# Prompt attention of a hybrid trunk layer: eight heads in turn, or two groups of four

**Profile.** How to read it: one execution, slowest core, us unless ns; L and a number is a source line. 1 busy time by engine, 2 the same in 40 slices (tenths; PEclk the granted TensorE clock), 3 DMA queues, 4 the chain that set the end, 5 groups by cost and what they waited for, 6 DMA issues and landing times.

```text
span 3938.1 us, 43481 instructions
## 1 busy us (share of the span) xinstructions
PE 3077.0 (78%) x13880; PEld 1767.5 (45%) x13880; DVE 2881.0 (73%) x6001; ACT 1407.9 (36%) x4049; POOL 1526.3 (39%) x1323
## 2 busy tenths in 40 slices
PE   7999977878777877787778777877787778776556
PEld 4655645445453545354525353635363536352112
DVE  2221458779869885988598869886978697768775
ACT  2211133524433443344333524362426242623223
POOL 1333133434434433443344434432444244325554
PEclk9999988898888879987998898989878988798779
DMA  7234379999999999998999999999999999999998
GB/s 265 103 112 165 109 294 395 425 381 366 399 421 382 397 360 404 369 412 357 411 389 388 412 419 358 402 426 415 365 375 405 406 371 377 396 377 400 427 427 367
DMA packets 242153, 1420.37 MB, mean 361 GB/s; under 512 B 27763, under 2 KB 53107, under 8 KB 94454
## 3 DMA queue, kind: packets, MB, share of 16 engines
q0 software_dynamic: 170784, 1223.91, 76.2%
q1 hardware_dynamic: 60070, 175.98, 11.6%
q10 hardware_dynamic: 11072, 17.70, 1.3%
HBM read 1384.57 MB, written 34.17 MB: 360 GB/s over the span
## 4 chain that ended last, share of the span: by engine, by line
PE 30%; DVE 29%; DMA 12%; ACT 8%; issue 6%; POOL 1%; DVEq 0%; POOLq 0%; PEldq 0%; ACTq 0%
DVE ex_rows L1610 12%; PE mx_ps L1596 11%; DMA ex_rows<-experts,mx_expert 6%; PE mx_ps L1261 4%; DMA mx_fac<-w_q 3%; DVE mx_acc L1620 3%; DMA mx_ex<-w_out 2%; PE mx_ps L1037 2%; PE mx_ps L1044 1%; PE mx_ps L1244 1%; PE mx_ps L1001 1%; ACT L1566 1%; DMA mx_xs<-w_q 1%; PE mx_ps L1040 1%; POOL ex_rows L1555 1%
## 5 line engine op out<-in xcount | busy, mean ns | idle before, releaser
L1555 POOL DMA_INDIRECT ex_rows<-experts,mx_expert x1152 | 1397.7, 1213 | 2029.2 <-PE mx_ps L1596 1210.1
L1596 PE MATMUL mx_ps<-ex_rows,ex_diag 128*128 128x512 f32 x2740 | 1494.0, 692 | 390.4 <-ACT ex_diag L1576 380.4
L1610 DVE CUSTOM_DVE_ANT_0 ex_rows<-ex_rows,mx_acc 128x1024 f32<-128x1024 f32 x1152 | 1371.3, 1222 | 141.0 <-DMA ex_rows<-experts,mx_expert 124.9
L1596 PEld LDWEIGHTS mx_ps<-ex_rows,ex_diag 128*128 128x128 f32 x2740 | 562.6, 218 | 1153.3 <-issue 1145.9
L1566 ACT ACTIVATE ex_coef<-ex_coef 128x1 f32<-128x1 f32 x1152 | 213.5, 200 | 1426.3 <-DVE ex_coef L1610 1423.4
L1620 DVE SCALAR_TENSOR_TENSOR mx_acc<-ex_rows,ex_coef,mx_acc 128x1024 f32<-128x1024 f32 x467 | 599.2, 1283 | 90.7 <-ACT ex_coef L1569 80.2
L1419 PE MATMUL mx_ps<-pj_w,pj_hT 128*128 128x432 f32 x768 | 294.1, 541 | 5.7 <-ACT mx_acc L1432 4.7
L1569 ACT ACTIVATE ex_coef<-ex_coef,mx_gate 128x1 f32<-128x1 f32 x1152 | 284.0, 285 | 10.8
L1576 ACT ACTIVATE ex_diag<-cn_ident,ex_coef 128x128 f32<-128x128 f32 x685 | 255.5, 394 | 10.9
L1419 PEld LDWEIGHTS mx_ps<-pj_w,pj_hT 128*128 128x128 f32 x768 | 147.3, 195 | 139.0 <-issue 136.2
L1566 ACT ACT_TABLE_LOAD x130 | 166.8, 1283 | 13.6 <-DVE ex_coef L1610 10.4
(11 more groups left out here) (316 smaller groups left out, 3945.6 us busy)
## 6 DMA issues: line engine op xcount, KB each, us to landing
mx_fac<-w_q SPq DMA_DIRECT2D x54, 512.0 KB, 11.6
mx_ex<-w_out SPq DMA_DIRECT2D x36, 512.0 KB, 9.4
mx_ex<-w_q SPq DMA_DIRECT2D x36, 512.0 KB, 13.7
ex_rows<-experts,mx_expert POOLq DMA_INDIRECT x1152, 10.8
mx_p_cur<-w_q SPq DMA_DIRECT2D x27, 512.0 KB, 13.1
mx_xs<-w_q SPq DMA_DIRECT2D x27, 512.0 KB, 14.0
proj_rows<-mx_acc ACTq DMA_DIRECT2D x48, 216.0 KB, 1.9
mx_fac<-w_out SPq DMA_DIRECT2D x18, 512.0 KB, 13.4
```

What stands on the lines that cost most here:

```text
L1555: pool.indirect_dma_start(rows[:, g % RING, :], None, A["experts"], bass.IndirectOffsetOnAxis(expert[:, t % 2, s:s + 1], 0))\
L1596: last = pe.matmul(bank(6 + c), diag[:, diags.due(t, n) % DIAGS, :], up[:, r, c * 512:(c + 1) * 512], start=n == 0, stop=n == len(on_pe(t) ...
L1610: dve.tensor_tensor_reduce(out=down[:, r, :], in0=down[:, r, :], in1=tn[:, :], scale=1.0, scalar=0.0, op0=ALU.mult, op1=ALU.add, accum_out ...
```

**Starting point.**

| | us |
|---|---|
| time, median of 3 runs (lowest to highest) | 3946.0 (3922.67 to 3954.18) |
| span of the profiled execution | 3938.1 |
| TensorE busy in it | 3077.0 (78%) |
| VectorE busy | 2881.0 (73%) |
| ScalarE busy | 1407.9 (36%) |
| GpSimd busy | 1526.3 (39%) |

**Computes.**

```python
def sink_attend(s, v, sinks, valid, out_spec):
    s = s.astype(jnp.float32)
    if valid is not None:
        s = jnp.where(valid, s, -jnp.inf)
    sink = sinks.astype(jnp.float32).reshape(A_KV_HEADS, A_GROUP, 1, 1)
    m = jnp.maximum(jnp.max(s, axis=-1, keepdims=True), sink)
    pr = jnp.exp(s - m)
    denom = jnp.sum(pr, axis=-1, keepdims=True) + jnp.exp(sink - m)
    return jnp.einsum(out_spec, pr / denom, v.astype(jnp.float32))
# (the queries were scaled before; afterwards each head is normed and the result goes to w_out)

def peer_block(t, ...):
    ...                                      # 128 experts of each token: indices and gates
    u = jnp.take(down, expert, axis=0)
    act = jax.nn.gelu(jnp.einsum('thed,td->the', u, t), approximate=False)
    vv = jnp.take(up, expert, axis=0)
    return jnp.einsum('the,thed->td', gate * act, vv)
```

**Modification.** For prompt tiles, the scores of four heads go into two adjacent banks, and there are two such groups. VectorE adds the mask, scales and takes the maximum (with the sink) in one instruction per head, all eight heads in a row, and negates the eight maxima at once. ScalarE then takes all eight exponentials and the sink's in a row. TensorE transposes the two groups, ScalarE copies each transposed group in one instruction, and the products with the values follow. The marks of the rows are now called at other places; how many rows belong to a mark stays as it was. VectorE calls mark 28 ahead of its wait for the gate, 29 and 30 ahead of the two groups, and 31 to 37 together behind the maxima. Buffers move: the scores take the whole of `pqk`, the transposed ones `arT` and `bk`. The sample tile keeps its heads in turn, with the fused instruction.

```diff
 # ScalarE, prompt tiles (before: the loop over heads, which the sample keeps)
-            for h in range(HEADS):
-                d = h % 2
-                slots.upto(29 + h)
-                act.wait_ge(max_ready.sem, max_ready.due(t, h + 1))
-                act.activation(m["sc"][d], m["sc"][d], ACT.Exp, bias=ast[:, 2, h:h + 1],
-                               scale=SCALE, accum_out=ast[:, 3, h:h + 1]).then_inc(pr_ready.sem, 1)
-                act.wait_ge(prT_out.sem, prT_out.due(t, h + 1))
-                act.activation(m["prT"][d], bank(m["prT_bank"][d])[:, 0:width],
-                               ACT.Copy).then_inc(prT_ready.sem, 1)
-            slots.upto(37)
-            act.wait_ge(sink_in.sem, sink_in.due(t, 1))
-            act.activation(ast[:, 4, :], ast[:, 4, :], ACT.Exp).then_inc(sink_exp.sem, 1)
+                slots.upto(30)
+                act.wait_ge(max_ready.sem, max_ready.due(t, 1))
+                for h in range(HEADS):
+                    ins = act.activation(m["sc"][:, h, :], m["sc"][:, h, :], ACT.Exp, bias=ast[:, 2, h:h + 1],
+                                         accum_out=ast[:, 3, h:h + 1])
+                    if h % 4 == 3:
+                        ins.then_inc(pr_ready.sem, 1)
+                act.wait_ge(sink_in.sem, sink_in.due(t, 1))
+                act.activation(ast[:, 4, :], ast[:, 4, :], ACT.Exp).then_inc(sink_exp.sem, 1)
+                for g in range(2):
+                    slots.upto(32 + 2 * g)
+                    act.wait_ge(prT_out.sem, prT_out.due(t, g + 1))
+                    act.activation(m["prT"][g], banks(m["prT_bank"][g], 2), ACT.Copy).then_inc(prT_ready.sem, 1)
 # VectorE
+            slots.upto(28)
             dve.wait_ge(gate_out.sem, gate_out.due(t, 1))
             dve.tensor_tensor(cat[:, 0:RW], y[:, :], bank(2), ALU.mult).then_inc(y_done.sem, 1)
 
             dve.wait_ge(mask_in.sem, mask_in.due(t, 16))
-            for h in range(HEADS):
-                d = h % 2
-                slots.upto(29 + h)
-                dve.wait_ge(sc_out.sem, sc_out.due(t, h + 1))
-                if h >= 2:
-
-                    dve.wait_ge(prT_out.sem, prT_out.due(t, h - 1))
-                link(dve.tensor_tensor(m["sc"][d], bank(m["sc_bank"][d])[:, 0:width],
-                                       m["amask"], ALU.add))
-                link(dve.tensor_reduce(ast[:, 0, h:h + 1], m["sc"][d], AX.X, ALU.max))
-                link(dve.tensor_scalar(ast[:, 1, h:h + 1], ast[:, 0, h:h + 1], SCALE, bc[:, SINK + h:SINK + h + 1],
-                                       ALU.mult, ALU.max))
-                dve.tensor_scalar(ast[:, 2, h:h + 1], ast[:, 1, h:h + 1], -1.0, None, ALU.mult)\
-                   .then_inc(max_ready.sem, 1)
+            def masked(dst, src, h):
+
+                return dve.tensor_tensor_reduce(out=dst, in0=src, in1=m["amask"], scale=SCALE,
+                                                scalar=bc[:, SINK + h:SINK + h + 1], op0=ALU.add, op1=ALU.max,
+                                                accum_out=ast[:, 1, h:h + 1])
...
+                for g in range(2):
+                    slots.upto(29 + g)
+                    dve.wait_ge(sc_out.sem, sc_out.due(t, g + 1))
+                    for h in range(4 * g, 4 * g + 4):
+                        at = (h % 4) * width
+                        last = masked(m["sc"][:, h, :], banks(m["sc_bank"][g], 2)[:, at:at + width], h)
+                link(last)
+                dve.tensor_scalar(ast[:, 2, :], ast[:, 1, :], -1.0, None, ALU.mult).then_inc(max_ready.sem, 1)
+            dve.tensor_tensor(ast[:, 4, :], B(SINK, HEADS), ast[:, 1, :], ALU.subtract).then_inc(sink_in.sem, 1)
             slots.upto(37)
-            dve.tensor_tensor(ast[:, 4, :], B(SINK, HEADS), ast[:, 1, :], ALU.subtract).then_inc(sink_in.sem, 1)
             dve.wait_ge(sink_exp.sem, sink_exp.due(t, 1))
...
 # TensorE, prompt tiles
+            def score_group(g):
+                for n in range(4):
+                    last = pe.matmul(ps[:, m["sc_bank"][g] + n // 2, (n % 2) * width:(n % 2 + 1) * width],
+                                     qT[half(g), n, :], m["keyT"][half(g), :], start=True, stop=True)
                 last.then_inc(sc_out.sem, 1)
...
+                score_group(0)
+                pe.wait_ge(y_done.sem, y_done.due(t, 1))
+                score_group(1)
+                for g in range(2):
+                    slots.upto(31 + g)
+                    pe.wait_ge(pr_ready.sem, pr_ready.due(t, g + 1))
+                    for n in range(8):
+                        last = pe.transpose(ps[:, m["prT_bank"][g] + n // 4, (n % 4) * P:(n % 4 + 1) * P],
+                                            m["sc"][:, 4 * g + n // 2, (n % 2) * P:(n % 2 + 1) * P], ident[:, :])
+                    last.then_inc(prT_out.sem, 1)
+                for g in range(2):
+                    slots.upto(33 + 2 * g)
+                    pe.wait_ge(prT_ready.sem, prT_ready.due(t, g + 1))
+                    for h in range(4 * g, 4 * g + 4):
+                        for n in range(nk):
+                            at = ((h % 4) * nk + n) * P
+                            last = pe.matmul(ps[:, m["o_bank"], h * HD:(h + 1) * HD], m["prT"][g][:, at:at + P],
+                                             m["kv"][:, n, P + g * HD:P + (g + 1) * HD], start=n == 0, stop=n == nk - 1)
+                    last.then_inc(o_out.sem, 1)
 # buffers and banks of the prompt tiles
-                "kv": part(bkT, 2 * P, (2, 256)), "amask": part(bkT, 0, (2 * P,)), "keyT": part(pqk, 8 * P, (2 * P,)),
-                "sc": two(pqk, 4 * P), "prT": two(pqk, 0),
-                "kt_bank": 4, "sc_bank": [5, 2], "prT_bank": [3, 4], "o_bank": 1, "y_banks": (0, 3),
+                "kv": part(bkT, 2 * P, (2, 256)), "amask": part(bkT, 0, (2 * P,)), "keyT": part(pqb, 0, (2 * P,)),
+                "sc": part(pqk, 0, (HEADS, 2 * P)), "prT": [part(arT, 0, (D,)), part(bk, 0, (D,))],
+                "kt_bank": 5, "sc_bank": [4, 2], "prT_bank": [4, 2], "o_bank": 1, "y_banks": (0, 3),
```

More of the change, by code:

```diff
@@ L49 @@
 W0_ROW, A0_ROW, KK_ROW = 32, 64, 96
-DVE_LINKS = 53
-DVE_LINKS_SAMPLE = 62
+DVE_LINKS = 30
+DVE_LINKS_SAMPLE = 46
 ROUTE_LINKS = 37
@@ L591, in mix_and_route @@
         qkT_ready = flag("qkT_ready")
[L592 to L597, removed]
+        sc_out = flag("sc_out", 2, HEADS)
+        max_ready = flag("max_ready", 1, HEADS)
+        pr_ready = flag("pr_ready", 2, HEADS)
+        prT_out = flag("prT_out", 2, HEADS)
+        prT_ready = flag("prT_ready", 2, HEADS)
+        o_out = flag("o_out", 2, HEADS)
         sink_in = flag("sink_in")
@@ L764, in mix_scalar @@
-            slots.upto(37)
-            act.wait_ge(sink_in.sem, sink_in.due(t, 1))
-            act.activation(ast[:, 4, :], ast[:, 4, :], ACT.Exp).then_inc(sink_exp.sem, 1)
+            if sample:
+                for h in range(HEADS):
+                    d = h % 2
+                    slots.upto(29 + h)
+                    act.wait_ge(max_ready.sem, max_ready.due(t, h + 1))
+                    act.activation(m["sc"][d], m["sc"][d], ACT.Exp, bias=ast[:, 2, h:h + 1],
+                                   accum_out=ast[:, 3, h:h + 1]).then_inc(pr_ready.sem, 1)
+                    act.wait_ge(prT_out.sem, prT_out.due(t, h + 1))
+                    act.activation(m["prT"][d], bank(m["prT_bank"][d])[:, 0:width],
+                                   ACT.Copy).then_inc(prT_ready.sem, 1)
+                slots.upto(37)
+                act.wait_ge(sink_in.sem, sink_in.due(t, 1))
+                act.activation(ast[:, 4, :], ast[:, 4, :], ACT.Exp).then_inc(sink_exp.sem, 1)
+            else:
+                slots.upto(30)
+                act.wait_ge(max_ready.sem, max_ready.due(t, 1))
+                for h in range(HEADS):
+                    ins = act.activation(m["sc"][:, h, :], m["sc"][:, h, :], ACT.Exp, bias=ast[:, 2, h:h + 1],
+                                         accum_out=ast[:, 3, h:h + 1])
+                    if h % 4 == 3:
+                        ins.then_inc(pr_ready.sem, 1)
+                act.wait_ge(sink_in.sem, sink_in.due(t, 1))
+                act.activation(ast[:, 4, :], ast[:, 4, :], ACT.Exp).then_inc(sink_exp.sem, 1)
+                for g in range(2):
+                    slots.upto(32 + 2 * g)
+                    act.wait_ge(prT_out.sem, prT_out.due(t, g + 1))
+                    act.activation(m["prT"][g], banks(m["prT_bank"][g], 2), ACT.Copy).then_inc(prT_ready.sem, 1)
@@ new lines, in mix_vector @@
+            if sample:
+                for h in range(HEADS):
+                    d = h % 2
+                    dve.wait_ge(sc_out.sem, sc_out.due(t, h + 1))
+                    if h >= 2:
+                        dve.wait_ge(prT_out.sem, prT_out.due(t, h - 1))
+                    link(masked(m["sc"][d], bank(m["sc_bank"][d])[:, 0:width], h))
+                    dve.tensor_scalar(ast[:, 2, h:h + 1], ast[:, 1, h:h + 1], -1.0, None, ALU.mult)\
```

(34 more changed lines are left out.)

**Effect.** Change in run time: -0.77%.

The changed kernel took 3916.93 us (median of 8 runs, 3904.03 to 3934.56), the kernel before 3945.74 us beside it (8 runs, 3922.67 to 3963.36): a ratio of 0.9923, 95% interval 0.9897 to 0.9949, so 20 to 41 us faster, 0.8%.

A forecast was written before the change was run, and what follows sets the result against it. Attention was taken as held by head-by-head handing over and, close behind, by row supply. Saving 13 us less 6 given back is 7 us a tile, 56 over eight tiles: 3946 to 3890 us, between 3825 and 3955.

The forecast's parts named there:

- "within 1%" class: Whole kernel: time within 1% of before, chance 0.33; faster by over 1% had 0.57, slower by over 1% 0.10.
- the same rows and weights must still come: Attention and next stage: DMA at 405 GB/s is already full use, so about half the saving is given back.
- the 6: Next stage, waiting for weights on shared DMA engines: 6 us a tile given back, about half of the saving.
- 13 us a tile: Saving on the path before anything is given back: 10 us of handing over and 3 us of gate wait.
- handing over between the engines: Attention, engines taking turns per head: fewer table loads and one pass over the scores save 10 us a tile.
- gate wait: VectorE's wait for the gate, 4.7 us at most, filled by a group of rows: 3 us a tile saved.
- the 7 us of the forecast: Net gain a tile, 13 less 6 us; 56 us over eight prompt tiles.
- The rival that was feared: VectorE runs seven marks' rows in one burst, drains the ring, weights come later: 3 us lost a tile, 3970 us.

The follow-up runs named there:

- the run beside it: The changed kernel, itself unaltered, run again beside the kernel before on one chip with every run's clock recorded: 3915.92 us (10 runs), ratio 0.9925.

**Why the prediction was right, and which term was off.**

**The cause of the outcome.** The change takes 9.1 us a tile off: 4.6 by filling VectorE's wait for the gate with rows, 3.4 in the attention and 1.1 in the output projection. The query stage behind them, in which TensorE multiplies 16 weight blocks that arrive while it runs, gives 6.2 us back (55.0 to 61.2 us), because there TensorE waits for weights from DMA engines that are full all the way: 66 MB a tile over these stages, at 413 GB/s before and 419 after. Less than 3 us a tile are kept, some 21 us over eight prompt tiles, of the 29 us measured (3945.74 to 3916.93); the rest goes with the granted clock, and by it the 21 us are uncertain too: at a clock of 0.877 two sets of runs put the gain at 12 and 21 us. The query stage's part is shown by taking bytes away: with 4.2 MB a tile less of query weights and the same matmuls the kernel before took 3885.8 and the changed one 3820.1 us, a gain of 66 us, the query stages nearly alike (48.9 and 49.8 us), and no wait for weights left in them.

**What was right.** The time forecast was 3890 us, within 3825 to 3955; the measured 3917 lies in the range, though by its size (0.8%) in the "within 1%" class that had a chance of 0.33, and not in the likeliest. That the same rows and weights must still come, at a DMA share already full, and that the next stage's weights would wait for it, is what happened. The forecast put 6 us a tile on it, and the query stage grew by 6.2. That the two agree so well is luck: the 6 was half of 13 by choice and wasn't counted from bytes. The Trainium skill, page "DMA: Bandwidth & Descriptors", section "Issuing engines are not separate DMA queues", says that transfers run on the same 16 DMA engines and interleave whichever engine started them. This case's trace agrees: with rows from GpSimd's queue landing later, the weights of the sync engine's queue took longer, the median from issue to landing of those into one buffer rising from 13.7 to 19.1 us (buffer and source, number of transfers, KB each, median us; before, then after):

```profile
mx_ex<-w_q SPq DMA_DIRECT2D x36, 512.0 KB, 13.7
```

```profile
mx_ex<-w_q SPq DMA_DIRECT2D x36, 512.0 KB, 19.1
```

The same page of the Trainium skill, section "Specifications", states a ceiling of 435 GB/s. No stage here ran above it; the highest reached 428.

**The term that was off.** The forecast took 13 us a tile away ahead of the give-back: 10 us of handing over between the engines and 3 us of gate wait. The gate wait gave more, 4.6 us. The handing over gave 3.4 us in the attention and 1.1 behind it. The work did go: ScalarE's busy time in one tile's attention fell from 45 to 23 us, three table loads were left of 18, and VectorE shed 5.0 us of work and 4.6 us of waiting for ScalarE, about the 10 us counted. That wait came once, behind the eighth head, and not from head to head as the forecast had it. But the forecast took all that comes back to come back in the next stage, and 5.3 us came back inside the attention: VectorE's dot products there waited 9.7 us for gathered rows, where they had waited 4.4. VectorE was at work or waiting for nearly all of the stage in both kernels, so its longer wait for rows went straight into the stage's length. With 13 replaced by 9.1 and 6 by 6.2, the forecast's sum gives 23 us over eight tiles. It also took the attention's 405 GB/s for full use; after the change the same stage ran at 424. An estimate by these figures shows how little there was to gain: 66.1 MB at 428 GB/s, the highest rate of a stage here, take 154 us, so of the 160.0 us before at most some 6 us a tile could go while the same bytes land in these stages, less than the 7 us of the forecast.

**The rival that was feared.** That VectorE's burst would drain the ring of rows and hold back the weights came true as a mechanism: its waits for rows rose from 125 to 218 us in the whole run. It didn't turn the sign. The grouped attention alone, without the rows ahead of the gate, has the burst too; it took 3932 us, a ratio of 0.996 (0.992 to 1.000), and not the 3970 us of a loss of 3 us a tile.

**What the two parts are worth.** The rows ahead of the gate alone took 3917.5 us, ratio 0.991 (0.988 to 0.995), by time as much as the whole change (0.992); grouped attention alone 0.996. That looks as if the parts didn't add up, but the intervals are as wide as the difference. At a clock of 0.877 the gate's rows alone lie 18 us below the kernel before, the attention alone 6 and both 21 in the run beside it; by stages the gate's rows alone kept 1.6 us a tile, the attention alone 0.6 and the two together 2.7. What is kept adds up within the noise, and the rows ahead of the gate, one added line, are most of it.

**What stays open.** The gate's rows alone gained more by time (21 to 48 us) than their stages show (13 us). Its runs also had the higher mean clock, 0.880 against 0.873; whether the change brings that about isn't shown: in the pair with fewer weight bytes the changed kernel had the lower clock. Why VectorE waits longer for rows in the attention is open as well: the full DMA engines and the burst of seven marks' rows would both do it, taking bytes of the query weights away left that stage as it was (55.7 and 55.9 us), and a version that spreads the burst over the attention wasn't tried.

**What to carry to other kernels.**

Where the DMA engines have a share of 1.00 over a stretch, count the bytes that must land in it before counting the engines' savings: bytes over the highest rate seen is about the least that the stretch can take (here 154 us, of 160 before and 157 after), and a stage made shorter than its bytes moves the remainder into the next one's waits. Look for the return not at the engine that was relieved but at the next transfer that something waits for. To test it, take bytes away and leave the matmuls' shapes alone, and compare the change with and without that room.

**What was not expected of the hardware.**

**The spread of the runs goes with the granted clock.** Executions of the kernel before ran from 3915.65 us at a mean clock of 0.887 to 3972.24 us at 0.864, along a line of 27 us for each 0.01 (24 runs on one chip): more than the change is worth. The trace shows one place: two tiles of one profiled execution, the same instructions, in stretches of 6 us. First one tile, where the clock fell to the lower of its two levels (0.50 of 2.4 GHz, 1.2 GHz), then another, where it stayed at the upper:

```profile
1752.00:1758.00 6.00, 4.59 (x40) 4.43 (x40) 4.71 (x6) 2.63 (x7) 1.56 (x2) 1.00 1.03 430
1758.00:1764.00 6.00, 3.47 (x20) 2.32 (x18) 5.89 (x7) 1.07 (x5) 2.89 (x3) 1.00 0.95 370
1764.00:1770.00 6.00, 4.71 (x28) 4.38 (x28) 5.32 (x8) 1.07 (x5) 2.87 (x2) 0.66 0.99 412
1770.00:1776.00 6.00, 6.00 (x24) 5.24 (x24) 1.26 (x2) 0.60 (x1) 0.00 (x0) 0.50 0.64 269
1776.00:1782.00 6.00, 6.00 (x52) 3.74 (x51) 3.15 (x5) 0.79 (x3) 0.51 (x1) 0.50 0.00 0
...
2146.00:2152.00 6.00, 6.00 (x43) 5.04 (x44) 5.49 (x7) 1.68 (x5) 0.00 (x0) 1.00 1.00 425
2152.00:2158.00 6.00, 2.18 (x23) 1.99 (x23) 5.90 (x8) 1.07 (x5) 4.85 (x4) 1.00 0.92 343
2158.00:2164.00 6.00, 6.00 (x44) 4.62 (x40) 4.67 (x8) 1.67 (x6) 0.92 (x1) 1.00 1.00 386
```

In the first tile TensorE was idle for part of the time while VectorE ran rows (busy 3.47 of 6 us), and the clock fell; in the second it was busy only 2.18 of 6 us and the clock held. The stage that follows, state transitions of the recurrent part, took 35.5 us in the first tile and 27.1 in the second. In the tile at the lower clock the gather ran dry too: in one of the 6 us stretches the DMA engines moved nothing.

**Matmuls over half of the rows cost more, not less.** With contractions over 64 rows in place of 128, in the same number and width, and their weights loaded for these rows alone, the query stage's clock was 0.75 in place of 0.94 in the tiles shown and the kernel before took 4040.57 us, 2.3% longer, with fewer bytes to load. In that tile TensorE was busy 10.9 us longer, and the DMA engines, at a share of 1.01, moved 314 GB/s in place of 406. With as many bytes left out but all 128 rows in the matmuls the clock of the stage was 0.93 and the kernel took 3885.80 us.
